# Weight loads of one whole unit of 1 MB into a ring of four, in place of halves of 512 KB into a ring of nine

### What does this kernel compute?

```python
h = layer_norm(x)
cb, cc, cx, q, k, v, g, a1, ga, gb = split(h @ w_in)
y_a = cb * short_conv(cc * cx)
gk  = log_sigmoid(a1 @ w_a2 + b_a2) / 16
o   = gla(q, k, v, gk, state)              # gated linear attention, 4 heads
y_b = rms(o) * gn_w * silu(g)
h   = layer_norm(ALPHA * h + (sigmoid(ga) * y_a + sigmoid(gb) * y_b) @ w_o)
y   = layer_norm(ALPHA * h + relu(h @ w1) ** 2 @ w2)
```

### What does the change do?

A unit is loaded by one transfer with 8 KB in each of the 128 rows, and the host lays the weights out so that a unit's row is contiguous. The ring has four slots of a whole unit (32 KB of a partition, before 36 KB). A slot is refilled when both halves of its unit are done, and whoever reads a half waits for the whole unit. The splitting and the products go half by half as before. At the start, unit 0 is issued behind the second quarter of `x_pre`, where half 0 was; half 1 was issued behind the fourth.

```diff
-RAW = 9
+RAW = 4
...
-        raw = sb("raw", [P, RAW, HALF])
+        raw = sb("raw", [P, RAW, UNIT])
...
-            def load_half(hf):
-                n, half = hf // 2, hf % 2
-                if hf >= RAW:
-                    last = hf - RAW
-                    if last in SPLIT_OF:
-                        sp.wait_ge(lo_pool if by_pool(last // 2, last % 2) else lo_ready, LOW_COUNT[last])
+            def load_unit(n):
+                if n >= RAW:
+                    last = n - RAW
+                    if native(last):
+                        sp.wait_ge(half_done, 2 * last + 2)
+                    elif by_pool(last, 0):
+                        sp.wait_ge(lo_pool, LOW_COUNT[2 * last + 1])
                     else:
-                        sp.wait_ge(half_done, last + 1)
+                        sp.wait_ge(lo_ready, LOW_COUNT[2 * last + 1])
                 kind, j, i = UNITS[n]
-                source = w_vs[2 * j + half, :, :] if kind == "VS" else w[2 * SHARED_OF[kind, j, i] + half, :, :]
-                sp.dma_start(raw[:, hf % RAW, :], source).then_inc(landed[hf % RAW], 16)
+                source = w_vs[j, :, :] if kind == "VS" else w[SHARED_OF[kind, j, i], :, :]
+                sp.dma_start(raw[:, n % RAW, :], source).then_inc(landed[n % RAW], 16)
...
-                if i % 2 == 1:
-                    load_half(i // 2)
+                if i == 1:
+                    load_unit(0)
...
-            for hf in range(2, 2 * len(UNITS)):
-                load_half(hf)
+            for n in range(1, len(UNITS)):
+                load_unit(n)
...
-                        pe.wait_ge(landed[hf % RAW], 16 * (hf // RAW + 1))
+                        pe.wait_ge(landed[unit % RAW], 16 * (unit // RAW + 1))
...
-                    act.wait_ge(landed[hf % RAW], 16 * (hf // RAW + 1))
-                    nc.scalar.activation(w_hi[:, p % PARTS, :], raw[:, hf % RAW, :], ACT.Copy).then_inc(hi_ready, 1)
+                    act.wait_ge(landed[n % RAW], 16 * (n // RAW + 1))
+                    nc.scalar.activation(w_hi[:, p % PARTS, :], raw[:, n % RAW, HALF * half:HALF * (half + 1)], ACT.Copy).then_inc(hi_ready, 1)
...
-    out = np.empty((len(SHARED), 2, P, HALF), np.float32)
+    out = np.empty((len(SHARED), P, 2, HALF), np.float32)
```

More of the change, by code:

```diff
@@ L589, in slab_unit @@
                         if native(unit):
-                            ins = nc.tensor.matmul(bank[0:n, :], tokens[:, kt, :].bitcast(F32), raw[:, hf % RAW, cols],
+                            ins = nc.tensor.matmul(bank[0:n, :], tokens[:, kt, :].bitcast(F32),
+                                                   raw[:, unit % RAW, HALF * half + kk * SLAB:HALF * half + (kk + 1) * SLAB],
                                                    start=first, stop=last)
@@ L1044, in split_low @@
                     dve.wait_ge(hi_ready, p + 1)
-                    tt(w_lo[:, p % PARTS, :], raw[:, hf % RAW, :], w_hi[:, p % PARTS, :].bitcast(F32), ALU.subtract)\
+                    tt(w_lo[:, p % PARTS, :], raw[:, n % RAW, HALF * half:HALF * (half + 1)], w_hi[:, p % PARTS, :].bitcast(F32), ALU.subtract)\
                         .then_inc(lo_ready, 1)
@@ L1388, in split_low @@
                         pool.wait_ge(hi_ready, p + 1)
-                        nc.gpsimd.tensor_tensor(w_lo[:, p % PARTS, :], raw[:, hf % RAW, :],
+                        nc.gpsimd.tensor_tensor(w_lo[:, p % PARTS, :], raw[:, n % RAW, HALF * half:HALF * (half + 1)],
                                                 w_hi[:, p % PARTS, :].bitcast(F32), ALU.subtract).then_inc(lo_pool, 1)
@@ L1458, in weight_units @@
 def weight_units(w_in, w_o, w1, w2):
-    out = np.empty((len(SHARED), 2, P, HALF), np.float32)
+    out = np.empty((len(SHARED), P, 2, HALF), np.float32)
     def tile(a):
-        return a.reshape(2, -1, P, a.shape[1]).transpose(0, 2, 1, 3).reshape(2, P, HALF)
+        return a.reshape(2, -1, P, a.shape[1]).transpose(2, 0, 1, 3).reshape(P, 2, HALF)
     matrix = {"wo": w_o, "up": w1, "down": w2}
@@ L1474, in weight_units @@
             out[n] = tile(w_in[rows, base[kind] + j * SLAB:base[kind] + (j + 1) * SLAB])
-    return out.reshape(2 * len(SHARED), P, HALF)
+    return out.reshape(len(SHARED), P, UNIT)
 def state_units(w_in, c):
     cols = w_in[:, WV:WV + HEADS * DV].reshape(2, KT // 2, P, VU, HEADS // VU, NCORES, VC)[:, :, :, :, :, c, :]
-    return np.ascontiguousarray(cols.transpose(3, 0, 2, 1, 4, 5)).reshape(2 * VU, P, HALF)
+    return np.ascontiguousarray(cols.transpose(3, 2, 0, 1, 4, 5)).reshape(VU, P, UNIT)
 def core_masks(first):
```

### What did one profiled run look like?

The page is one execution under the profiler, slowest core; times in us unless marked ns, Lnnn a source line. Parts: engine busy times, 40 slices in busy tenths (PEclk is TensorE's granted clock), DMA queues, the critical chain, the costliest instruction groups (busy, mean ns, idle before and its releaser), DMA issues.

```text
span 969.1 us, 9838 instructions; the slowest of 8 cores (955.3 to 969.1 us)
## 1 busy us (share of the span) xinstructions
PE 860.8 (89%) x3502; PEld 528.9 (55%) x3502; DVE 610.2 (63%) x723; ACT 522.8 (54%) x601; POOL 49.6 (5%) x90
## 2 busy tenths in 40 slices
PE   6999998899999999979887688998888888888894
PEld 4655766767777665344445455554555534444442
DVE  5386488667667656656677675555566655555555
ACT  1464757455555655545567565555555555454552
POOL 2000000000000000010300110000010000000000
PEclk9999999999999999989987778989899998999998
DMA  9899899889999988998999969999999999999992
GB/s 278 289 308 296 264 303 304 256 283 332 298 339 300 325 242 275 318 324 294 331 316 338 316 219 307 334 330 338 319 353 334 335 333 316 329 336 333 329 340 99
DMA packets 82081, 295.90 MB, mean 305 GB/s; under 512 B 9221, under 2 KB 10020, under 8 KB 82032
## 3 DMA queue, kind: packets, MB, share of 16 engines
q1 hardware_dynamic: 80560, 290.26, 91.3%
q0 software_dynamic: 1472, 5.01, 1.5%
HBM read 292.54 MB, written 2.69 MB: 305 GB/s over the span
## 4 chain that ended last, share of the span: by engine, by line
PE 42%; DMA 36%; DVE 12%; ACT 7%; issue 3%; SPq 1%; ACTq 0%; DVEq 0%
DMA raw<-in_w 35%; PE dbank L590 12%; DVE w_lo L1045 8%; PE dbank L593 7%; PE dbank L594 7%; ACT w_hi L839 5%; PE tbank L706 3%; PE dbank L651 2%; PE dbank L653 2%; PE dbank L652 2%; PE g L611 1%; PE g L788 1%; DMA x_pre<-in_x_pre 1%; PE g L618 1%; PE g L766 1%
## 5 line engine op out<-in xcount | busy, mean ns | idle before, releaser
L1045 DVE TENSOR_TENSOR w_lo<-raw,w_hi 128x1024 fp32r<-128x1024 f32 x410 | 493.3, 1224 | 290.3 <-ACT w_hi L839 285.0
L839 ACT ACTIVATE w_hi<-raw 128x1024 fp32r<-128x1024 f32 x412 | 430.1, 1057 | 284.8 <-DMA raw<-in_w 258.7
L593 PE MATMUL dbank<-w_hi,act_s 128*102 128x512 f32 x480 | 215.0, 448 | 17.5 <-DVE w_lo L1045 9.9
L594 PE MATMUL dbank<-w_lo,act_s 128*102 128x512 f32 x480 | 196.3, 409 | 0.0
L590 PE MATMUL dbank<-raw,act_s 128*102 128x512 f32 x384 | 175.8, 602 | 0.0
L593 PE MATMUL dbank<-w_hi,big 128*102 128x512 f32 (+1 forms) x240 | 108.0, 450 | 27.9 <-DVE w_lo L1045 25.8
L593 PEld LDWEIGHTS dbank<-w_hi,act_s 128*102 128x102 f32 x480 | 84.0, 175 | 67.9 <-issue 21.5
L590 PEld LDWEIGHTS dbank<-raw,act_s 128*102 128x102 f32 x384 | 65.1, 172 | 85.8 <-issue 81.4
L594 PEld LDWEIGHTS dbank<-w_lo,act_s 128*102 128x102 f32 x480 | 84.2, 175 | 32.7 <-issue 7.8
L594 PE MATMUL dbank<-w_lo,big 128*102 128x512 f32 (+1 forms) x240 | 98.1, 409 | 0.0
L593 PEld LDWEIGHTS dbank<-w_hi,big 128*102 128x102 f32 (+1 forms) x240 | 41.7, 174 | 76.8 <-DVE w_lo L1045 51.9
(11 more groups left out here) (229 smaller groups left out, 554.3 us busy)
## 6 DMA issues: line engine op xcount, KB each, us to landing
raw<-in_w SPq DMA_DIRECT2D x544, 512.0 KB, 10.6
raw<-in_w_vs SPq DMA_DIRECT2D x4, 512.0 KB, 10.3
z<-in_s POOLq DMA_DIRECT2D x4, 512.0 KB, 10.8
out_gla_s<-z POOLq DMA_DIRECT2D x4, 512.0 KB, 7.6
x_pre<-in_x_pre SPq DMA_DIRECT2D x4, 480.0 KB, 10.4
mask_core<-in_masks POOLq DMA_DIRECT2D x1, 380.5 KB, 8.4
x_own<-in_x_own SPq DMA_DIRECT2D x1, 304.0 KB, 3.2
out_y<-on SPq DMA_DIRECT2D x4, 72.0 KB, 1.7
```

Source lines behind the costliest of these rows:

```text
L593: nc.tensor.matmul(bank[0:n, :], tokens[:, kt, :], hi[:, cols], start=first, stop=False)
L594: ins = nc.tensor.matmul(bank[0:n, :], tokens[:, kt, :], lo[:, cols], start=False, stop=last)
L839: nc.scalar.activation(w_hi[:, p % PARTS, :], raw[:, hf % RAW, :], ACT.Copy).then_inc(hi_ready, 1)
L1045: tt(w_lo[:, p % PARTS, :], raw[:, hf % RAW, :], w_hi[:, p % PARTS, :].bitcast(F32), ALU.subtract)\
```

### How long did it take before?

| what | value |
|---|---|
| time, median of 3 runs | 969.35 us |
| the profiled execution, its own time | 970.89 us |
| its span on the slowest core (core 6) | 969.1 us |
| spans of the 8 cores | 955.3 to 969.1 us |
| TensorE, VectorE, ScalarE busy | 89%, 63%, 54% |
| DMA moved | 295.90 MB, mean 305 GB/s |
| 16 DMA engines, share taken by the sync queue | 91.3% |

### What was expected?

The prediction took 650 to 943 us as bound by full DMA queues and earlier stretches by busy TensorE. Less run-ahead +4, blocked refills +5 and longer rows -4 us made about +5 us: 974 us, range 957 to 988.

### Did it help?

The kernel now needs 3.4% more time.

The changed kernel takes 1002.99 us (median of 4 runs, 1002.66 to 1004.53), the kernel before on the same chip 970.54 us: a ratio of 1.0337, 95% interval 1.0316 to 1.0359. That is 32 us slower.

A forecast was written before the change was run, and what follows sets the result against it.

The forecast's parts named there:

- a chance of only 0.45 for slower: Whole kernel: chances were faster 0.35, within 0.3% 0.20, slower 0.45.
- 9.0 us instead of 11.8: Weight ring: time left for a transfer per turn after the slot is held, 11.8 us for halves, 9.0 us for units.
- That still keeps the queue fed in the steady state: Steady state: 9.0 us left against 3.13 us for a unit's bytes feeds the queue, with less reserve.
- blocked refills in the stretches before 650 us, a guess of 5 us: Before 650 us: slots multiplied unsplit come free a half later and delay refills behind them, +5 us, under 1%.
- the 4 us for less run-ahead at the start, between the halves of the layer and at the end: Start, mid-layer stall and end: a half unit less run-ahead costs up to 1.6 us each, +4 us.
- the second subtraction as time that a slot is held: Weight ring: a unit is held for one rounding and two subtractions, about 3.5 us, against about 2.3 us for a half.
- a higher rate with longer rows, -4 us: DMA-bound 293 us, from 650 to 943 us: longer rows raise the rate by a guessed 1 to 2%, -4 us.
- The rival, 960 us through a rate 4% higher: Same 293 us: 8 KB rows and half the transfers save 12 us, ring costs 3 us; faster overall had 0.35.

### Why was the prediction too low?

The main cause: the ring now keeps less in flight, and its readers start later. The kernel was slowed by its buffering and not by its transfers. Added one after the other to the kernel before (971.58 us), with a unit of 1 MB still coming as two halves, a ring of eight halves instead of nine cost 12.4 us, refilling a slot only when its whole unit is done another 16.0 us, and reading no half before its whole unit has landed another 17 to 19 us, 1019.05 us or a ratio of 1.0485 in all; the single 1 MB transfers with 8 KB rows gave back some 16 us, which leaves the measured 1002.99 us, a ratio of 1.0337. That these prices hold in this order is shown; in another order each might differ.

- **Direction right, with a chance of only 0.45 for slower; mechanism right in part.** The prediction worked out that a slot is held longer and that less time is left for a transfer, 9.0 us instead of 11.8. The median from issue to landing went from 10.6 to 8.9 us. Times the mean rate that is an estimate of 10.6 us x 305 GB/s = 3.2 MB under way before and 8.9 us x 295 GB/s = 2.6 MB after.
- **The step that failed: "That still keeps the queue fed in the steady state", and with it the size of "blocked refills in the stretches before 650 us, a guess of 5 us".** The 9.0 us were set against the 3.13 us of a unit's own bytes, as if slots came free at an even pace. They do not: one wait for a slot that TensorE multiplies unsplit lasted 15.3 us, longer than the 12.5 us that the bytes of all four slots last at 335 GB/s, and from 116 to 120 us the DMA share was 0.00. The queue was not kept fed: on the slowest core it was busy for 91.3% of the span before and for 84.7% after. Together with the 4 us for less run-ahead at the start, between the halves of the layer and at the end, the ring was to cost 9 us. The ring of eight halves alone costs 12.4 us, and release by units 16.0 us on top. Up to the last `wo` product the 8 cores slipped by 20.3 us on average. What should have warned is two rows together: the refilling queue already waited 693 of 969 us for a slot (430.9 us for TensorE, 262.0 us for VectorE), and in every window up to 600 us the DMA share was below 1.00 (0.89 to 0.97), so there a later release could become a later transfer. The waits alone don't tell this, as the queue waited as much where the share was 1.00. The guess of under 1% had no row behind it.
- **A term that was missing: reading by whole units.** The prediction counted the second subtraction as time that a slot is held, but not as time that ScalarE, VectorE and TensorE stand idle until the second half is there. This alone measured 17 to 19 us, as much as the release by units. On the timeline ScalarE waits 3.35 us and then rounds two halves in a row for 2.00 us, where before it rounded each half as it came.
- **The term "a higher rate with longer rows, -4 us": near in size, but not in the stretch it was meant for, and not the main gain.** With three kernels of equal buffering on one chip, 8 KB rows in place of 4 KB runs gave 3.5 us (1005.32 to 1001.87 us), with overlapping intervals, so it is not settled that they gave anything. One transfer in place of two, which the sum did not price, gave 12.6 us (1017.95 to 1005.32 us). The stretch that the term was worked out on was no longer DMA-bound: its share fell from 1.00 to 0.96, and its rate from 335 to 329 GB/s.
- **The rival, 960 us through a rate 4% higher, did not happen.** It took the full queue for granted in the very stretch where the coarser ring empties it.

The Trainium skill, "SBUF — State Buffer", section "The DMA setup-cost knee", advises to coalesce DMA-bound transfers into the largest single transfer. The runs agree as far as the transfer goes (12.6 us for one of 1 MB in place of two of 512 KB at equal buffering), and the 47 us that the buffering of whole units cost here outweigh it.

### What carries over to other kernels?

A transfer's size is also the grain of the ring: it sets how soon a reader may start, how soon a slot comes free and how many slots there are. Where the refilling queue waits for the consumers of the ring while the DMA share is below 1.00, price these three before the gain of a larger transfer, one at a time and with the old transfers. Compare also the longest wait for a slot, and not the even turn alone, with the time that the ring's bytes last. Here one half slot, 4 KB of a partition, was worth 10 us (992.59 against 1002.99 us) to 12 us (971.58 against 983.97 us).

### What did the runs show of the hardware?

Transfers of 64 partitions, 512 KB each with 8 KB rows, kept the DMA engines busy for 97.7% of the span and yet moved 218 GB/s; with transfers of all 128 partitions the kernels here moved 318 to 335 GB/s in the windows in which the queue was nearly full (share 0.95 to 1.00), also when each unit came as two transfers. The whole kernel took 1357.03 us, 1.37 times the kernel before. The Trainium skill, "SBUF — State Buffer", section "Door 1: The DMA port swizzle", says that such a transfer reaches only half of the ports on SBUF's side, with about 218 GB/s as the limit; the trace agrees within a few per cent (on the slowest core 215 GB/s from 100 to 550 us and 221 from 600 to 1000 us). The Trainium skill, on the same page, section "Can I just issue two DMAs to hit both halves?", says that two transfers to the two halves don't make up for it, which this kernel, whose every unit is such a pair, shows as well.
